# Spreading the last expert's rows by a 0/1 product and rebuilding the final norm of a decoder layer

## The diff under test

- The last expert's (63) rows are not scattered. ScalarE and VectorE split them into a high and a low part; TensorE multiplies both by a 0/1 matrix (token number equal to the row's index), which gives a full block of 128 tokens in each of eight banks, and VectorE adds these to the odd experts' loaded rows.
- The shared sum sh_acc is stored into the even experts' row buffer before the expert loop, instead of clearing that buffer, and the even scatters add to it. So one sum of two operands for each block closes the accumulation.
- The down weights of expert 63 are rounded before its silu, into another buffer, and their low part is made by VectorE alone; GpSimd's half for expert 62 comes behind the scatter of expert 61.
- The odd rows are loaded as soon as expert 61's scatter has landed, the even rows behind expert 62's.
- The final norm takes the mean from a sum that the last addition accumulates, the variance from ScalarE's squares of the centred rows with an accumulated sum, and applies gain and bias in two VectorE passes that each do two operations. GpSimd has no part in it.

The diff, cut to its core (buffer declarations, semaphores and the overflow rounds, which these inputs' counts decide on, are left out):

```diff
-    def d_hi(n):
-        return w_hi[(3 * n + 1) % 4][:, :].rearrange("p (k n) -> p k n", k=2)
+    def d_hi(n, last=False):
+        return w_hi[(3 * n + (3 if last else 1)) % 4][:, :].rearrange("p (k n) -> p k n", k=2)
...
+    def spread_bank(b, j):
+
+        return bank[((7, 1), (2, 3), (0, 4), (5, 6))[b][j]]
...
         load_first(3)
+        for b in range(TB):
+            emptied_v(sp, ("yd", b, 1))
+            sp.dma_start(y_dram[0][b * P:(b + 1) * P, :], sh_acc[:, b, :]).then_inc(acc_stored, 16)
 
         with sp.Fori(1, E // SLOTS) as i:
             for n in range(SLOTS):
...
-        sp.wait_ge(scattered[0], 16 * (E // 2))
-        load_rows(0, 0)
+        sp.wait_ge(scattered[1], 16 * (E // 2 - 1))
+        for b in range(TB):
+            load_rows(1, b)
         sp.wait_ge(routed, COUNTED)
         most = sp.value_load(cnt_i[0:1, 0:1], min_val=0, max_val=T)
-        sp.wait_ge(scattered[1], 16 * (E // 2))
+        sp.wait_ge(scattered[0], 16 * (E // 2))
...
         sp.wait_ge(rounds_done, 1)
-        load_rows(1, 0)
-        for b in range(1, TB):
+        for b in range(TB):
             load_rows(0, b)
-            load_rows(1, b)
         out_rows = out[0].rearrange("(b p) d -> p b d", p=P)
...
         for b in range(TB):
-            if b < TB - 1:
-                sp.wait_ge(finished, b + 1)
-            else:
-                sp.wait_ge(finished_last, 1)
+            sp.wait_ge(finished, b + 1)
             sp.dma_start(out_rows[:, b, :], sh_acc[:, b, :]).then_inc(stored, 16)
         sp.wait_ge(stored, 16 * TB)
...
-        for i in range(2):
-            for b in range(TB):
-                pool.dma_start(y_dram[i][b * P:(b + 1) * P, :].rearrange("p (j c) -> p j c", j=4),
-                               zeros[:, :].unsqueeze(1).to_broadcast([P, 4, 256])).then_inc(y_cleared, 16)
+        for b in range(TB):
+            pool.dma_start(y_dram[1][b * P:(b + 1) * P, :].rearrange("p (j c) -> p j c", j=4),
+                           zeros[:, :].unsqueeze(1).to_broadcast([P, 4, 256])).then_inc(y_cleared, 16)
...
+        pool.wait_ge(s_filled, NO_S["shT", TB - 1] + 1)
+        pool.iota(token_row[:, :], [[1, T]], base=0, channel_multiplier=0, allow_small_or_imprecise_dtypes=True).then_inc(tables, 1)
+
         def expert(e, n, first=False, last=False):
-            lo_half(e, n)
+            ending = isinstance(e, int) and e >= E - 2
+            if not ending:
+                lo_half(e, n)
             if not first:
                 scatter_e(e - 1, n - 1, first=isinstance(e, int) and e - 1 < 2)
+            if ending and not last:
+                lo_half(e, n)
             if not (isinstance(e, int) and e >= E - AHEAD):
                 gather_e(e + AHEAD, n + AHEAD)
 
+        pool.memset(eps2[:, :], LN_EPS).then_inc(tables, 1)
+        pool.wait_ge(acc_stored, 16 * TB)
         run_experts(pool, expert)
-        scatter_e(E - 1, E - 1)
         pool.wait_ge(routed, COUNTED)
         most = pool.value_load(cnt_i[0:1, 0:1], min_val=0, max_val=T)
-        for i in range(2):
-            pool.wait_ge(scattered[i], 16 * (E // 2))
...
-
-        for b in range(1, TB):
-            pool.wait_ge(rows_loaded[0][b], 16)
-            pool.tensor_tensor(sh_acc[:, b, :], sh_acc[:, b, :], yr[0][:, b, :], ALU.add).then_inc(other_sums, 1)
-        wait_dma(pool, "b2")
-        for b in range(TB - 1):
-            pool.wait_ge(gained, b + 1)
-            pool.tensor_tensor(sh_acc[:, b, :], sh_acc[:, b, :], b2[:, :], ALU.add).then_inc(finished, 1)
...
         def expert(e, n, first=False, last=False):
             if not last:
                 round_gu(e + 1, n + 1)
+            if last:
+                act.wait_ge(d_loaded[(n + 2) % SLOTS], (e - n % SLOTS) * 4 + 16)
+                act.wait_ge(down_summed, 2 * e - 2)
+                act.activation(d_hi(n, True), Wd[(n + 2) % SLOTS], ACT.Copy).then_inc(d_his, 1)
             act.wait_ge(gu_summed, e + 1)
             if not first:
                 act.wait_ge(h_made, e)
             act.activation(sg[0:CAP, :], bank[0][0:CAP, 0:FE], ACT.Silu).then_inc(silu_made, 1)
             if not last:
                 transpose_x(e + 1, n + 1)
-            act.wait_ge(d_loaded[(n + 2) % SLOTS], (e - n % SLOTS) * 4 + 16)
-            act.activation(d_hi(n), Wd[(n + 2) % SLOTS], ACT.Copy).then_inc(d_his, 1)
+            if not last:
+                act.wait_ge(d_loaded[(n + 2) % SLOTS], (e - n % SLOTS) * 4 + 16)
+                act.activation(d_hi(n), Wd[(n + 2) % SLOTS], ACT.Copy).then_inc(d_his, 1)
             if not first:
                 finish_y(e - 1, n - 1, first=isinstance(e, int) and e - 1 < 2)
             act.wait_ge(hT_summed, e + 1)
...
         transpose_x(0, 0)
         run_experts(act, expert)
-        finish_y(E - 1, E - 1)
+        act.wait_ge(scattered[1], 16 * (E // 2 - 1))
+        for j in range(2):
+            cols = slice(j * 512, (j + 1) * 512)
+            act.wait_ge(down_summed, 2 * E - 1 + j)
+            act.activation(y_last_hi[0:CAP, cols], bank[5 + j][0:CAP, :], ACT.Copy, scale=slot_weight((E - 1) % UNROLL)).then_inc(last_his, 1)
...
+        act.wait_ge(tables, 9)
         for b in range(TB):
-            act.wait_ge(stats2, STATS * (b + 1))
-            act.activation(rstd2[:, b:b + 1], rstd2[:, b:b + 1], ACT.Sqrt).then_inc(root2, 1)
-            act.wait_ge(inverse2, 2 * (b + 1))
-            act.activation(sh_acc[:, b, :], sh_acc[:, b, :], ACT.Identity, scale=rstd2[:, b:b + 1],
-                           bias=shift2[:, b:b + 1]).then_inc(centred, 1)
+            act.wait_ge(summed2, 2 * (b + 1))
+            act.activation(yr[0][:, b, :], sh_acc[:, b, :], ACT.Square, bias=away2[:, b:b + 1],
+                           accum_out=rstd2[:, b:b + 1]).then_inc(rooted2, 1)
+            act.wait_ge(rooted2, 2 * b + 1)
+            act.activation(rstd2[:, b:b + 1], rstd2[:, b:b + 1], ACT.Sqrt, bias=eps2[:, 0:1], scale=1.0 / D).then_inc(rooted2, 1)
...
+            if last:
+                dve.tensor_copy(idx_f[0:CAP, :], idx_u[0:CAP, n % UNROLL:n % UNROLL + 1]).then_inc(picks_made, 1)
+                dve.wait_ge(tables, 8)
+                dve.wait_ge(picks_made, 1)
+                dve.tensor_scalar(picks[0:CAP, :], token_row[0:CAP, :], idx_f[0:CAP, 0:1], None, ALU.is_equal).then_inc(picks_made, 1)
+                dve.wait_ge(d_his, e + 1)
+                dve.tensor_tensor(Wd_lo[(n + 2) % SLOTS], Wd[(n + 2) % SLOTS], d_hi(n, True), ALU.subtract).then_inc(d_lo_v, 1)
             if not last:
                 gu_rest(e + 1, n + 1, 0)
                 gu_rest(e + 1, n + 1, 1)
@@ -1404,9 +1429,10 @@
                 transpose_x(e + 1, n + 1)
             if not tail:
                 make_slots(e + AHEAD, n + AHEAD)
-            dve.wait_ge(d_his, e + 1)
-            s = (n + 2) % SLOTS
-            dve.tensor_tensor(Wd_lo[s][:, 0, :], Wd[s][:, 0, :], d_hi(n)[:, 0, :], ALU.subtract).then_inc(d_lo_v, 1)
+            if not last:
+                dve.wait_ge(d_his, e + 1)
+                s = (n + 2) % SLOTS
+                dve.tensor_tensor(Wd_lo[s][:, 0, :], Wd[s][:, 0, :], d_hi(n)[:, 0, :], ALU.subtract).then_inc(d_lo_v, 1)
             dve.wait_ge(hT_hi_made, e + 1)
             dve.tensor_tensor(hT_lo[:, :, 0:CAP], slots4(bank[4])[:, 0:2, :], hT_hi[:, :, 0:CAP], ALU.subtract).then_inc(hT_lo_made, 1)
...
         transpose_x(0, 0)
         run_experts(dve, expert)
 
-        dve.wait_ge(rows_loaded[0][0], 16)
-        dve.tensor_tensor(sh_acc[:, 0, :], sh_acc[:, 0, :], yr[0][:, 0, :], ALU.add).then_inc(first_sum, 1)
-
         dve.engine_nop().then_inc(over["shift"], 1)
+        for j in range(2):
+            cols = slice(j * 512, (j + 1) * 512)
+            dve.wait_ge(last_his, j + 1)
+            dve.scalar_tensor_tensor(y_last_lo[0:CAP, cols], bank[5 + j][0:CAP, :], slot_weight((E - 1) % UNROLL),
+                                     y_last_hi[0:CAP, cols], ALU.mult, ALU.subtract).then_inc(last_los, 1)
+        dve.wait_ge(acc_stored, 16 * TB)
+        for b in range(TB):
+            dve.wait_ge(rows_loaded[1][b], 16)
+            for j in range(2):
+                cols = slice(j * 512, (j + 1) * 512)
+                dve.wait_ge(spread_summed, 2 * b + j + 1)
+                dve.tensor_tensor(sh_acc[:, b, cols], yr[1][:, b, cols], spread_bank(b, j)[:, :], ALU.add).then_inc(spread_sums, 1)
+
         most = dve.value_load(cnt_i[0:1, 0:1], min_val=0, max_val=T)
...
-        def statistics(b):
+        def whole_sum(b):
 
             acc = sh_acc[:, b, :]
-            dve.wait_ge(rows_loaded[1][b], 16)
-            if b:
-                dve.wait_ge(other_sums, b)
-            else:
-                dve.wait_ge(first_sum, 1)
-            dve.tensor_tensor(acc, acc, yr[1][:, b, :], ALU.add).then_inc(stats2, 1)
-            dve.wait_ge(stats2, STATS * b + 1)
-            for c in range(2):
-                dve.bn_stats(bn2[:, b, c, :], acc[:, c * 512:(c + 1) * 512]).then_inc(stats2, 1)
```

(142 more changed lines are left out.)

## The computation

```python
def moe_ffn(x, ...):
    top_idx, top_w = route(xt, w_router, router_bias)
    routed = routed_experts(xt, top_idx, top_w, w_e_gate, w_e_up, w_e_down)
    shared = swiglu(xt, w_s_gate, w_s_up, w_s_down)
    return routed + shared

# each expert: y = swiglu(xt[tok], w_gate[e], w_up[e], w_down[e]) * wt ; acc[tok] += y
x = layer_norm(ALPHA * x + moe_ffn(x, ...), ln2_g, ln2_b)
```

## Where the time went without the edit

| what | value |
|---|---|
| time, median of 3 runs | 1011.06 us (1009.92 to 1011.14) |
| profiled execution: its own time | 1009.54 us |
| profiled execution: span | 1007.8 us |
| TensorE busy, share of the span | 92% |
| VectorE, ScalarE, GpSimd busy | 74%, 66%, 60% |
| chain that ended last: TensorE | 79% |
| chain that ended last: VectorE, DMA, ScalarE, GpSimd | 9%, 6%, 3%, 1% |
| moved from and to HBM over the span | 289 GB/s |

### One profiled run, no edit

The page is one execution under the profiler, slowest core; times in us unless marked ns, Lnnn a source line. Parts: engine busy times, 40 slices in busy tenths (PEclk is TensorE's granted clock), DMA queues, the critical chain, the costliest instruction groups (busy, mean ns, idle before and its releaser), DMA issues.

```text
span 1007.8 us, 13810 instructions
## 1 busy us (share of the span) xinstructions
PE 922.6 (92%) x4338; PEld 677.6 (67%) x4338; DVE 743.2 (74%) x1255; ACT 664.4 (66%) x858; POOL 605.0 (60%) x255
## 2 busy tenths in 40 slices
PE   6999699899998999999999899999999998999920
PEld 2666475568654777777777677777777776777710
DVE  0559956667856888787878778888787877878627
ACT  2344245752225888888888788887888887888731
POOL 1327042000004788878887578888888885888635
PEclk9999799999999999999999999999999999999975
DMA  9461003341573799999999999999999999999653
GB/s 350 174 209 42 0 1 137 123 172 43 232 310 119 280 357 372 342 370 348 371 360 359 364 373 358 361 363 368 356 365 357 363 351 336 354 343 364 185 157 125
DMA packets 52527, 275.01 MB, mean 273 GB/s; under 512 B 10472, under 2 KB 11240, under 8 KB 26640
## 3 DMA queue, kind: packets, MB, share of 16 engines
q1 hardware_dynamic: 34704, 232.86, 60.4%
q0 software_dynamic: 16048, 39.90, 15.7%
q10 hardware_dynamic: 1744, 1.86, 0.6%
HBM read 257.77 MB, written 33.57 MB: 289 GB/s over the span
## 4 chain that ended last, share of the span: by engine, by line
PE 79%; DVE 9%; DMA 6%; ACT 3%; issue 2%; POOL 1%; SPq 0%; ACTq 0%; POOLq 0%; DVEq 0%
PE bank L1486 70%; PE bank L1491 9%; DMA W<-in_w_e_up 4%; DVE sel L1104 2%; DVE top L1098 2%; DVE sh_acc L1470 1%; DMA y_rows<-y,idx_u 1%; ACT w_hi L896 1%; DMA yr<-y_rows 0%; DMA rel<-in_rel_bias 0%; DVE oh L1302 0%; DVE w_lo L1360 0%; DVE bn L1456 0%; DVE xgT_lo L1376 0%; DVE sh_acc L1453 0%
## 5 line engine op out<-in xcount | busy, mean ns | idle before, releaser
L1360 DVE TENSOR_TENSOR w_lo<-W,w_hi 128x2048 fp32r<-128x2048 f32 x128 | 296.4, 2321 | 107.9 <-ACT w_hi L896 107.9
L633 POOL TENSOR_TENSOR w_lo<-W,w_hi 128x1024 fp32r<-128x1024 f32 x64 | 218.4, 3413 | 103.2 <-ACT w_hi L951 103.2
L896 ACT ACTIVATE w_hi<-W 128x2048 fp32r<-128x2048 f32 x128 | 244.8, 1915 | 51.8 <-PE bank L1486 43.6
L1486 PE MATMUL bank<-w_hi,xgT_hi 128*96 128x512 f32 x512 | 207.3, 405 | 2.9 <-issue 1.7
L1486 PE MATMUL bank<-w_hi,xgT_lo 128*96 128x512 f32 x512 | 203.2, 397 | 0.0
L1486 PE MATMUL bank<-w_lo,xgT_hi 128*96 128x512 f32 x512 | 201.7, 394 | 0.0
L617 POOL DMA_INDIRECT y_rows<-y,idx_u x64 | 193.7, 3027 | 13.1 <-issue 8.6
L611 POOL DMA_INDIRECT xg<-x_rows,idx_u x64 | 113.3, 1770 | 23.5 <-issue 19.0
L951 ACT ACTIVATE w_hi<-W 128x2048 fp32r<-128x2048 f32 x64 | 122.4, 1912 | 0.0
L1486 PE MATMUL bank<-w_hi,hT_hi 128*128 128x512 f32 x256 | 105.7, 413 | 2.8 <-POOL w_lo L633 2.8
L1486 PEld LDWEIGHTS bank<-w_hi,xgT_hi 128*96 128x96 f32 x512 | 83.2, 163 | 36.3 <-issue 2.6
(11 more groups left out here) (228 smaller groups left out, 1384.7 us busy)
## 6 DMA issues: line engine op xcount, KB each, us to landing
W<-in_w_e_gate SPq DMA_DIRECT2D x64, 1024.0 KB, 10.9
W<-in_w_e_up SPq DMA_DIRECT2D x64, 1024.0 KB, 17.9
W<-in_w_e_down SPq DMA_DIRECT2D x64, 1024.0 KB, 13.1
w_chan<-in_w_chan SPq DMA_DIRECT2D x4, 1024.0 KB, 26.1
y_rows<-zeros POOLq DMA_DIRECT2D x8, 512.0 KB, 7.6
w_out_sb<-in_w_out SPq DMA_DIRECT2D x2, 2048.0 KB, 8.6
yr<-y_rows SPq DMA_DIRECT2D x8, 512.0 KB, 6.2
xT<-in_xT SPq DMA_DIRECT2D x4, 512.0 KB, 11.1
```

What stands on the lines that cost most here:

```text
L633: pool.tensor_tensor(Wd_lo[s][:, 1, :], Wd[s][:, 1, :], d_hi(n)[:, 1, :], ALU.subtract).then_inc(d_lo_p, 1)
L896: act.activation(gu_hi(n, j), half(Wgu[(n + 2) % SLOTS], j), ACT.Copy).then_inc(gu_his, 1)
L1360: dve.tensor_tensor(half(Wgu_lo[s], j), half(Wgu[s], j), gu_hi(n, j), ALU.subtract).then_inc(gu_los, 1)
L1486: return pe.matmul(dst, lhsT, rhs, start=start, stop=stop)
```

## On the chip

The edit saved 1.4% of the run time.

| | before | after |
|---|---|---|
| time, median | 1011.1 us (1009.92 to 1014.37, 4 runs) | 998.27 us (995.66 to 1000.48, 4 runs) |
| ratio, 95% interval | | 0.9855 (0.9825 to 0.9884) |
| profiled execution: its own time, span | 1009.54 us, 1007.8 us | 998.27 us, 996.5 us |
| last gate/up product ends | 957.45 us | 962.39 us |
| from there to: last down product starts | 5.78 us | 4.18 us |

By the medians the kernel is 12.8 us faster, by the ratio 14.7 us (12 to 18 us by its interval). The last gate/up product is the last work that both kernels do alike, so the lines behind it count from its end. "First whole-row sum" is VectorE's addition after which the first block of 128 tokens is complete.

A forecast was written before the change was run, and what follows sets the result against it. DMA was taken to saturate the expert loop, left unchanged; behind the last gate/up product a serial chain sets the end. Earlier split, row path and norm end near 989.3 instead of 1003.3: 1011.1 - 14 = 997 us, range 991 to 1003.

The forecast's parts named there:

- The early split: Before the last down product: with its low weights split earlier by VectorE, it starts about 1.4 us sooner.
- the norm: Final norm: three VectorE passes of 1.25 us and about 0.45 us per block, 16.8 us from 972.5 us, ending near 989.3.
- the step on the last even rows: Before the final sums: expert 62's scatter hangs on an earlier product, so its rows should land meanwhile; no wait was priced.
- the 14 us forecast: Whole gain, all behind the last gate/up product: 1011.1 us less 14 gives 997; the loop's own work unchanged.
- The small delay that the forecast allowed for: Before the last down product: a short delay from GpSimd's new order; no size of its own.
- The row path: Behind the last down product: row split, 16 matmuls and eight VectorE additions replace scatter and reload, done at about 971.5 us.
- The end: Behind the norm's last pass: the store follows as before.
- The store and the loop: 2 MB store at 310 to 330 us, DMA share 0.38: given nothing; slower case (chance 0.04), loop disturbed by 16 us, 1013 us.

## Review

### Why the prediction was right, and where it missed

The forecast was 997 us, in a range of 991 to 1003 us; the kernel took 998.27 us (before: 1011.1 us). The early split and the norm came out near their reckoned sizes; the step on the last even rows did not hold. That the total came so close is in part luck: the end of the kernel gave 2.2 us more than the 14 us forecast, and in this pair of profiles the loop took 4.94 us back, and neither was foreseen.

**The main cause of the gain.** The serial end of the kernel, from the end of the last gate/up product to the end of the span, shrank from 50.35 to 34.11 us. That is the main cause, and its largest part is the final norm, 25.47 to 16.54 us: gain and bias are folded into two VectorE passes a block, and no GpSimd pass runs beside them. Next is the way of the last rows, whose first block is summed 14.55 us after that product instead of 20.40 us: a 0/1 product and additions from its result now bring them, and no scatter and reload. With the old norm put back alone the kernel took 1005.27 us, a ratio of 0.991 instead of 0.9855 to the kernel before; with the last expert's scatter put back 1004.83 us, a ratio of 0.9919. In kernel time each of the two costs some 6 us; the intervals of those ratios (each about 0.003 to either side) don't rank them. But with the scatter put back, 2 MB of row loads ran beside it instead of 512 KB, so from the last down product to the first whole-row sum that kernel took 2.34 us more than the kernel before; against the kernel before, this part of the row path gained 4.25 us. The early split of the last down weights and the sum of two operands were not put back alone; what they gave is read from rows.

**The early split of the last down weights** was to bring 1.4 us. It brought 1.60 us: the last down product starts 4.18 us after the last gate/up product instead of 5.78 us. The small delay that the forecast allowed for didn't come: the low half of hT was ready 4.08 us after the last gate/up product in both kernels. VectorE's split took 4.78 us beside GpSimd's pass, and 2.28 us in the run with the old norm all on VectorE and ScalarE, where it began as GpSimd's pass ended; it was off the chain all the same, since the last down product started 4.16 us after the last gate/up product there, and 4.18 us here.

**The row path.** The forecast let the norm's first sum begin 15.05 us after the last gate/up product (972.5 less 957.45); it began after 14.55 us. But the step behind it, that the rows of the expert before (62) land while the last expert's are spread, was wrong. VectorE was done with the spread rows and waited 0.8 us for the even rows (the buffer into which the even experts scatter): the chain runs through expert 62's scatter (6.70 us) and the row load (3.19 us). Three other profiles of the same row path show the sum begin after 13.68, 17.38 and 17.45 us: in the first the rows landed just in time, in the two others VectorE waited 2.7 and 2.5 us for them. The change creates this: the odd rows' 2 MB now load while that scatter is in flight. With the last scatter put back, and no row load beside expert 62's scatter, that scatter let the next load go 4.70 us after its issue; with the loads beside it, it took up to 9.47 us. The 6.12 us that the forecast read for the last scatter of the kernel before already held a load of 512 KB beside it. By the Trainium skill's page "DMA: Bandwidth & Descriptors" (Issuing engines are not separate DMA queues), DMAs issued by SyncE and by GpSimd run on the same 16 DMA engines and interleave; these numbers agree that they share, and don't tell interleaving from waiting behind.

**The norm** was sized at 16.8 us, by three passes of 1.25 us for a block and 0.45 us of short steps; it took 16.54 us. The passes and short steps were priced rightly: the sum that also accumulates took 1.22 us, as a plain addition, and the passes with two operations 1.285 us. The rival reading, that the old norm was slow because GpSimd worked beside it, is not enough: with the old norm all on VectorE and ScalarE the stage still took 23.93 us, and 22.52 us with GpSimd adding the bias. Taking the bias from GpSimd gave back the 2.1 us by which the last gain pass was stretched (3.32 instead of 1.22 us), but cost three VectorE passes of 1.23 us; the new form needs no pass for the bias alone. About 3 more of the 8.9 us are GpSimd's additions of loaded rows, which went with the change to a sum of two operands; that is read from rows (an idle 0.84 us and a gain pass of 3.24 instead of 1.22 us), and no run put it back alone.

**The end.** The forecast kept the 4.5 us from the last pass to the end of the span. It became 3.02 us. This step missed by 1.5 us, on the good side.

**The store and the loop.** The forecast gave nothing for the 2 MB store of the shared sum, which it placed between 310 and 330 us (it was issued in four parts from 292.8 to 312.5 us). In the pair of profiles the last gate/up product ended 4.94 us later in the changed kernel, which looks like its price. The runs don't bear that out: with the store taken out and the clear of that buffer put back, that product ended at 961.83 us and the kernel took 999.1 us (ratio 0.9846, 0.9822 to 0.987). The delay came in steps: by the issue times of the gate weights the changed kernel was 0.7 us ahead at 282 us, 2.4 us behind at 335 us and 5.3 us behind at 578 us. In the first step TensorE's granted clock (levels 2.4 and 1.2 GHz, given as the mean over a stretch) was 0.91 of full speed from 312 to 350 us instead of 1.00. In the last step it was 0.50, the lower level, from 572 to 574 us, after TensorE had been busy 7.33 of the 10 us up to 570 us (7.37 us in the kernel before, where the clock then stayed at 1.00); 24 matmuls from 571.44 us on took 7.22 us, where 24 of the kernel before took 5.64 us. But at the head of the loop the clock was 0.91 in three profiles with the store and 1.00 in a fourth, and without the store 1.00 in the kernel before and 0.91 in the changed one. In 14 further runs the kernel before took 1010.36 to 1016.53 us, so its profiled execution, 1009.54 us, was a short one. An estimate from the ratio: the whole gain is 14.7 us (12 to 18) and that behind the loop 16.24 us in this pair, so the loop lost about 1.6 us, and by the interval of the ratio anything from 4.5 us lost to 1.5 us gained. A small price of the store is thus not excluded; the 4.94 us are not shown to be one.

Not settled: why the end after the last pass is 1.4 us longer in the two kernels in which GpSimd adds the bias (4.44 and 4.48 us, against 3.0 to 3.1 us in the four others), though the last store lands 2.6 us after its issue in all; what makes the clock fall in one execution and not in the next; and whether the even rows would come sooner if the odd ones were loaded at another time. None of these was tried.

### What to carry to other kernels

Once nothing streams any more, price the end as a chain of passes, transfers and waits from a common last event, and not by busy shares: here the change took 16 of the 50 us that lay behind an event that both kernels share. A product with a 0/1 matrix can take the place of the last scatter and its reload, about 4 to 7 us here, but what is loaded earlier for it then runs beside the scatter that is left. Before a shift in one pair of profiles is put down to a change, take the suspected part out alone.

### What the runs showed of the hardware

- A VectorE pass with two operands in SBUF, 128 x 1024 in float32, took 1.22 us alone and 3.24 to 3.32 us when GpSimd had started an addition on SBUF operands just before; when VectorE came first, GpSimd's pass took 3.2 instead of 2.34 us. By the Trainium skill's page "SBUF — State Buffer" (Who interferes with whom), a VectorE instruction with two SBUF inputs contends with a GpSimd instruction that reads SBUF; the trace agrees: 3.32 us is near the 2.25 us that GpSimd's pass still ran and a pass of VectorE's own (1.22 us).
- An indirect scatter that adds up to 96 rows let the transfer that waited for it go 4.64 and 4.70 us after its issue when alone; it landed after 6.12 us beside a row load of 512 KB and after 5.74 to 9.47 us beside 2 MB of them.
- VectorE's addition with an accumulated sum took 1.22 us, as a plain addition, and 0.08 us more to read the sum; ScalarE's squares with an accumulated sum took 1.14 us and 0.19 us to read it.
